# Weight blocks of four row groups by 512 columns, four PSUM banks open at once, and earlier gathers of the past, in an eight-core decoder step

## The chip, the cores and the metric

The kernel runs on all eight cores of one Trainium2 chip, one program on each. The metric is the device time in microseconds of the slowest core; a lower one is better. One execution was also recorded by the hardware profiler, and every row below comes from it. Engines are named as the profile names them: PE (TensorE, with PEld for its weight loads), DVE (VectorE), ACT (ScalarE), POOL (GpSimd) and SP (SyncE).

## What is computed

One layer of a hybrid decoder, in fp32, for a prompt of 512 rows and for 8 sample sequences of 8 new rows with a paged past of 512 rows. Cut to what matters here:

```
h = rmsnorm(x, g_mix);  z = h @ w_in + b_in           # 1024 x 8208 weights
aq, ak, av, af, mq, mk, mv, mi, mf, mo, cb, cc, cx, ga, gm, gc = split(z)
past_k, past_v, past_logf = cache[page_table]          # sample rows only
ya = softmax attention with decay sum(log_sigmoid(af)) # 8 heads x 64
ym = sigmoid(mo) * rmsnorm(mLSTM(mq, mk, mv, mi, mf))  # 4 heads x 128
yc = cb * causal_conv3(cc * cx)
x += (sig(ga)*(ya @ w_oa) + sig(gm)*(ym @ w_om) + sig(gc)*(yc @ w_oc)) @ w_o
h2 = rmsnorm(x);  ua, ub = split(h2 @ w_up)            # 1024 x 2 x 2816
x += (silu(causal_conv3(ua) + b) * ub) @ w_down        # 2816 x 1024
x += sigmoid(rmsnorm(x) @ w_ple_gate) * (p @ w_ple);   y = rmsnorm(x)
```

## The kernel before

**Division.** Each core owns 64 prompt rows (with a few rows of halo for the convolutions) and one sample sequence. Keys and values of the prompt (kinds `ak`, `av`, `mk`, `mv`, listed in `KV`) are computed by every core for all 520 rows, in two halves of 260; every other product is for a core's own 74 to 78 rows.

**Jobs.** A *job* is one column tile of 128 columns of one product (for a `KV` kind, one half of the rows), over its whole depth: 8 row groups of 128 for most kinds, 4 for `oa`, `om`, `oc`, 22 for `down`. `JOBS` lists them in the order ak, aq, av, cc, cx, cb, gc, oc, mk, mq, mv, mo, ga, oa, gm, om, wo, then ua and ub in turn, two tiles of each, then emb, down and pg. A job accumulates in PSUM bank `job % SLOTS` of four, and starts when the result of job-4 has been taken out of that bank. `product` (L1034 to L1108) computes one job. Only `down` opens two banks and walks its blocks (`down_pair`, L1110).

**Weights.** SP streams them from HBM in blocks of 1 MB into a ring of five (`RING`, issue at L615). Block n is issued once block n-5 has been used for the last time. A block of before is 2 column tiles by 8 row groups, so each contiguous run in HBM is 256 columns, 1 KB; `oa`, `om` and `oc` have 4 tiles by 4 groups, with runs of 2 KB. Blocks of `w_in` are read at the pitch of that matrix, 32,832 bytes, and a partition takes 8 successive rows of it.

**Splitting.** fp32 products that must be exact are made from two parts of the weight: `w_hi` = the weight rounded (ACT, L781, four buffers) and a remainder `w_lo` or `w_lob` = weight minus `w_hi`, 128x1024 each. The remainder is computed on POOL (L669) for the first two and for every even one of the `PAIRED` kinds, on DVE (L1427) otherwise. Both `ring` and `w_hi` are in SBUF. PE takes `w_hi` first (L1053, L1054, L1074) and then the remainder (L1057, L1079). Kinds `ua`, `wo`, `oa`, `om`, `oc`, `emb`, `down` and `pg` take the ring directly (L1104, L1120).

**Steps.** All other work of the layer is cut into named steps, tied by `behind` and `after` to the end of a job; each engine runs its share when it comes to that job. At the start: `past_rows` (DVE turns the page table into the row numbers `idx`, L1455) and `past` (POOL gathers `l_past`, `k_c`, `v_c` by indirect DMA, four instructions each, L689 to L697, then loads `m` and `c_st`, L699 and L700) stand behind the fourth job; `gates` (PE, L1139 to L1141) behind the fifth needs `ws_lo`, which POOL makes in `gate_rest` (L682); `forget_turn` (PE, L1148) behind the eighth needs `l_past`. The constants come in two loads: `ident` (128 columns, from ACT's queue at the very start) and the rest of `cst`, about 958 KB, which SP issues behind its third weight block. `idx` needs the column `row` of the second.

**ConvFFN.** For each `ua` tile DVE takes the result out of PSUM (`u_f`, L1683 and L1684) and makes the convolution (`y_f`, L1688 to L1690), ACT makes `s_f`, POOL `yr_f` (L749). For each `ub` tile DVE makes `rest`, `t_f` and `hid` (L1694 to L1696).

## Time and profile before

| | us |
|---|---|
| median of 3 runs | 514.88 (512.02 to 516.43) |
| the profiled execution | 512.87 |
| its span, slowest core (core 3) | 511.1 |
| spans of all cores | 504.9, 485.6, 497.1, 511.1, 494.3, 502.9, 506.2, 494.2 |
| mean granted clock of core 3 | 0.92 of full speed |

The span runs from a core's first to its last instruction. Times are in microseconds; a row's idle time stands in brackets with what ended it. PE's sequence is the job list, so a wait of PE can be placed by its line: L1148 is the first use of the gathered log forget values, L1079 a remainder in a `PAIRED` job. DVE, ACT and POOL run in their own program order.

### The profile page before, as it was taken

The numbers are of one execution on the slowest core, as the hardware profiler recorded it, in microseconds if no ns is written. First come the engines' busy times: TensorE is split into PE (matmuls) and PEld (weight loads), VectorE is DVE, ScalarE is ACT, GpSimd is POOL, SyncE is SP. The second block draws the span as 40 slices with busy tenths as digits, with TensorE's granted clock in tenths as the row PEclk, the third lists the DMA queues.
The fourth block names the chain that finished last, engine by engine and source line by source line (L and its number), as shares of the span: only waits on it lengthen the run. The fifth ranks groups of instructions, "written<-read, shape, count | busy, mean of one in ns | idle before, by whom it ended". The sixth has DMA issues, their size and how long they took to land.

```text
span 511.1 us, 9216 instructions; the slowest of 8 cores (485.6 to 511.1 us)
## 1 busy us (share of the span) xinstructions
PE 435.5 (85%) x3646; PEld 399.5 (78%) x3646; DVE 223.4 (44%) x525; ACT 198.4 (39%) x423; POOL 151.8 (30%) x132
## 2 busy tenths in 40 slices
PE   3399607999799999979999986499888887999995
PEld 2299607998474679979999686499888787899995
DVE  3340304336862236262242365153888888600034
ACT  6233702258462323362482252316443332311132
POOL 9041580047231001300294024301454554300001
PEclk9789866999899999989997979599989999999998
DMA  7773448757473379314456265899998998688931
GB/s 206 95 119 95 121 110 271 193 99 156 149 222 127 66 136 220 98 57 141 129 130 207 54 173 137 251 276 295 292 285 254 280 290 266 228 253 274 304 102 23
DMA packets 83631, 91.79 MB, mean 180 GB/s; under 512 B 2646, under 2 KB 78675, under 8 KB 83584
## 3 DMA queue, kind: packets, MB, share of 16 engines
q1 hardware_dynamic: 81732, 88.18, 61.2%
q0 software_dynamic: 1712, 2.95, 3.5%
q8 instruction: 29, 0.48, 0.4%
q14 instruction: 14, 0.11, 0.1%
q10 hardware_dynamic: 144, 0.07, 0.1%
HBM read 90.02 MB, written 1.17 MB: 178 GB/s over the span
## 4 chain that ended last, share of the span: by engine, by line
PE 47%; DMA 21%; DVE 15%; ACT 7%; issue 5%; SPq 3%; POOL 1%; ACTq 0%; DVEq 0%; POOLq 0%
PE psum L1104 9%; DMA ring<-in_w_in 9%; DMA cst<-in_cst 8%; PE psum L1120 8%; PE psum L1053 4%; PE psum L1054 4%; DVE t_f L1695 4%; PE psum L1057 4%; DMA l_past<-in_cache_logf,idx 4%; PE psum L1074 3%; DVE w_lob L1427 3%; SPq L615 2%; ACT w_hi L781 2%; PE psum L1079 2%; DVE y_f L1688 1%
## 5 line engine op out<-in xcount | busy, mean ns | idle before, releaser
L669 POOL TENSOR_TENSOR w_lob<-ring,w_hi 128x1024 bf16<-128x1024 f32 x35 | 86.5, 2472 | 181.8 <-ACT w_hi L781 103.5
L781 ACT ACTIVATE w_hi<-ring 128x1024 fp32r<-128x1024 f32 x86 | 90.3, 1054 | 43.9 <-DMA ring<-in_w_in 43.8
L1053 PE MATMUL psum<-a_hi,w_hi 128*128 128x260 f32 x256 | 66.3, 294 | 7.8 <-ACT w_hi L781 7.8
L1074 PE MATMUL psum<-h_two,w_hi 128*128 128x208 f32 (+1 forms) x384 | 60.9, 306 | 8.9 <-ACT w_hi L781 8.9
L1054 PE MATMUL psum<-a_lo,w_hi 128*128 128x260 f32 x256 | 65.2, 290 | 0.0
L1074 PEld LDWEIGHTS psum<-h_two,w_hi 128*128 128x128 f32 x384 | 53.4, 214 | 13.4 <-issue 13.3
L1104 PE MATMUL psum<-a_own,ring 128*128 128x112 f32 x480 | 59.6, 285 | 0.0
L1104 PEld LDWEIGHTS psum<-a_own,ring 128*128 128x128 f32 x480 | 58.0, 201 | 0.0
L1053 PEld LDWEIGHTS psum<-a_hi,w_hi 128*128 128x128 f32 x256 | 50.3, 196 | 8.3 <-ACT w_hi L781 8.0
L1427 DVE TENSOR_TENSOR w_lob<-ring,w_hi 128x1024 bf16<-128x1024 f32 x35 | 46.3, 1323 | 12.0 <-ACT w_hi L781 11.9
L1054 PEld LDWEIGHTS psum<-a_lo,w_hi 128*128 128x128 f32 x256 | 50.2, 196 | 0.0
L1120 PE MATMUL psum<-hid,ring 128*128 128x112 f32 (+1 forms) x352 | 39.8, 275 | 0.0
L1057 PE MATMUL psum<-a_hi,w_lo 128*128 128x260 f32 x256 | 36.7, 287 | 3.5 <-DVE w_lo L1427 3.5
L1120 PEld LDWEIGHTS psum<-hid,ring 128*128 128x128 f32 x352 | 39.6, 192 | 0.1
L1057 PEld LDWEIGHTS psum<-a_hi,w_lo 128*128 128x128 f32 x256 | 33.6, 193 | 3.7 <-DVE w_lo L1427 3.7
L841 ACT ACTIVATE rest<-psum,cols 128x76 f32<-128x76 f32 (+1 forms) x48 | 15.4, 321 | 53.6 <-PE psum L1079 53.6
L1079 PE MATMUL psum<-h_b,w_lob 128*128 128x78 bf16 x384 | 24.9, 213 | 5.8 <-DVE w_lob L1427 4.2
L1427 DVE TENSOR_TENSOR w_lo<-ring,w_hi 128x1024 fp32r<-128x1024 f32 x14 | 17.1, 1221 | 23.5 <-PE psum L1057 18.7
L749 POOL TENSOR_TENSOR yr_f<-y_f,rstd 128x74 f32<-128x74 f32 x22 | 17.3, 786 | 32.8 <-DVE y_f L1690 32.8
L818 ACT ACTIVATE s_f<-y_f 128x74 f32<-128x74 f32 x22 | 5.9, 267 | 54.4 <-DVE y_f L1690 54.4
L1695 DVE SCALAR_TENSOR_TENSOR t_f<-s_f,yr_f 128x74 f32<-128x74 f32 x22 | 24.5, 1114 | 0.0
L1074 PE MATMUL psum<-a_two,w_hi 128*128 128x208 f32 (+1 forms) x176 | 24.3, 281 | 0.0
(365 smaller groups left out, 647.9 us busy)
## 6 DMA issues: line engine op xcount, KB each, us to landing
ring<-in_w_in SPq DMA_DIRECT2D x32, 1024.0 KB, 19.6
ring<-in_w_up SPq DMA_DIRECT2D x22, 1024.0 KB, 6.9
ring<-in_w_down SPq DMA_DIRECT2D x8, 1024.0 KB, 6.4
ring<-in_w_o SPq DMA_DIRECT2D x4, 1024.0 KB, 11.8
ring<-in_w_ple_gate SPq DMA_DIRECT2D x4, 1024.0 KB, 6.9
ring<-in_w_down SPq DMA_DIRECT2D x4, 768.0 KB, 5.9
xs<-in_xp SPq DMA_DIRECT2D x4, 512.0 KB, 7.0
ring<-in_w_oc SPq DMA_DIRECT2D x2, 1024.0 KB, 11.2
```

The costliest lines, as they stand in the source:

```text
L669: pool.tensor_tensor(low_part(t), source_tile(t), w_hi[:, t % HI_BUFS].bitcast(F32), ALU.subtract).then_inc(lo_pool, 1)
L749: pool.tensor_tensor(yr_f[:, i % 4, :], y_f[:, i % 4, :], rstd[:, 2:NB], ALU.mult).then_inc(yr_ready, 1)
L781: act.activation(w_hi[:, t % HI_BUFS], source_tile(t), ACT.Copy).then_inc(hi_ready, 1)
L1053: pe.matmul(dst, w_hi[:, t % HI_BUFS, k, :], a_hi[:, k, cols_], start=(k == 0), stop=False)
L1054: pe.matmul(dst, w_hi[:, t % HI_BUFS, k, :], a_lo[:, k, cols_], start=False, stop=False)
L1057: last = pe.matmul(dst, w_lo[:, t % 2, k, :], a_hi[:, k, cols_], start=False, stop=(k == depth - 1))
L1074: pe.matmul(bank[:, 0:n], w_hi[:, t % HI_BUFS, k, :], two[:, 2 * k * wide:2 * k * wide + n], start=(k == 0), stop=False)
L1079: last = pe.matmul(bank[:, 0:wide], w_lob[:, t % LO_ROOMS, k, :], one[:, k, :], start=False, stop=(k == depth - 1))
L1104: last = pe.matmul(bank[:, 0:w], weight(job, k), moving[:, k * n:k * n + w], start=(k == 0), stop=(k == depth - 1))
L1120: last = pe.matmul(psum[:, (job + j) % SLOTS, 0:w], ring_tile(m, kt, tiles)[:, k - k0, j * P:(j + 1) * P], hidden[:, k * NC:k * NC + w], s ...
L1427: dve.tensor_tensor(low_part(t), source_tile(t), w_hi[:, t % HI_BUFS].bitcast(F32), ALU.subtract).then_inc(lo_dve, 1)
L1695: link(dve.scalar_tensor_tensor(t_f[:, i % 4, :], s_f[:, i % 4, :], 1.0, yr_f[:, i % 4, :], ALU.add, ALU.mult))
```

## The change

**Blocks and jobs.** `stream` now makes groups of four column tiles. A block is 4 tiles by 4 row groups: again 1 MB, with contiguous runs of 512 columns, 2 KB. A group of depth 8 has two blocks, m0 and m1; `down` has two groups with six blocks each; the last two tiles of `ua` and of `ub` stay as one block of 2 tiles by 8 groups. `PARTS` lists pairs of job and block: the four open jobs take m0 one after the other, then m1 one after the other. So all four end within the last four half jobs, and the work tied to their ends comes together. A `KV` group has eight jobs: four of them take m0 and m1, then the next four take m0 and m1 again.

**Remainders.** A unit of `w_hi` or of a remainder is still 128x1024, now two tiles by four groups, and there are 86 as before. Which engine makes it goes by the same rule. Where it stands in an engine's program (`HI_AT`, `LO_AT`) is worked out from the first part that needs it and from when its buffer comes free. A new semaphore `part_done` is counted where a block or a unit ends inside a job.

**The past.** `past_rows` and `past` move from behind the fourth job to behind the first. The column `row` moves beside `ident` into the early load, and `idx` waits for that. `forget` on DVE takes over the wait for the rest of `cst`. The last transposes of the input use a bank of their own.

```diff
+def group(kind, i0, n, depths):
+    first, j0 = len(blocks), len(jobs)
+    k0 = 0
+    for kt in depths:
+        blocks.append((kind, i0, n, k0, kt))
+        k0 += kt
...
+        at_once = 4
+        for j in range(j0, len(jobs), at_once):
+            for m in mine:
+                for job in range(j, min(j + at_once, len(jobs))):
+                    parts.append((job, m))
...
-        cols("ua", b)
-        cols("ub", b)
+        group("ua", 4 * g, 4, (4, 4))
+        group("ub", 4 * g, 4, (4, 4))
...
+    need_ = first_needing(UNIT_FIRST[t_])
+    HI_JOB[t_] = min(max(first_done(UNIT_LAST[t_ - HI_BUFS]) if t_ >= HI_BUFS else 0, need_ - AHEAD), need_)
+    LO_AT.setdefault(min(max(HI_JOB[t_] + 1, first_done(UNIT_LAST[LO_BEFORE[t_]]) if LO_BEFORE[t_] >= 0 else 0), need_), []).append(t_)
...
+behind(at("ak", 0, 0), ("past_rows",), ("past",))
-behind(at("ak", 1, 1), ("past_rows",), ("past",))
...
     parts["ident"] = np.eye(P)
+    parts["row"] = np.arange(P)[:, None]
...
-            return k if k < KD - 1 else 1
+            return k
...
-                sp.dma_start(cst[:, P:ncst], d["cst"][:, P:ncst]).then_inc(cst_in, 16)
+                sp.dma_start(cst[:, P + 1:ncst], d["cst"][:, P + 1:ncst]).then_inc(cst_in, 16)
...
-                    return w_in[:, :, o:o + tiles * P]
+                    return w_in[:, k0:k0 + kt, o:o + tiles * P]
...
+                passed(sp, LAST_PART[n - RING])
...
-                dve.wait_ge(cst_in, 16)
+                dve.wait_ge(ident_in, 16)
                 dve.tensor_scalar(idx[:], pages[:], float(PAGE), c("row"), ALU.mult, ALU.add).then_inc(idx_ready, 1)
...
+                dve.wait_ge(cst_in, 16)
                 dve.scalar_tensor_tensor(lsg[:], gs[:], 0.0, ge[:], ALU.min, ALU.subtract).then_inc(lsg_ready, 1)
```

POOL in the first key group, before: the remainder of the gate weights (`ws_lo`) comes first, then the twelve gathers and two loads.

```order
L669 TENSOR_TENSOR w_lo<-ring,w_hi 128x1024 [waits hi_ready]
L682 TENSOR_TENSOR ws_lo<-ws,ws_hi 128x768 [waits wshi_ready]
L689 DMA l_past<-in_cache_logf,idx 128x8 [waits zeroed,idx_ready]
L689 DMA l_past<-in_cache_logf,idx 128x8 x3
L694 DMA k_c<-in_cache_k,idx 128x512 [waits xt_done]
L694 DMA k_c<-in_cache_k,idx 128x512 x3
L697 DMA v_c<-in_cache_v,idx 128x512 x4
L699 DMA m_131<-in_m_st 4x1
L700 DMA c_st<-in_C_st 128x4x128
```

After, the same stretch (line numbers are those of the changed kernel):

```order
L695 TENSOR_TENSOR w_lo<-ring,w_hi 128x1024 [waits hi_ready]
L715 DMA l_past<-in_cache_logf,idx 128x8 [waits zeroed,idx_ready]
L715 DMA l_past<-in_cache_logf,idx 128x8 x3
L720 DMA k_c<-in_cache_k,idx 128x512 [waits xt_done]
L720 DMA k_c<-in_cache_k,idx 128x512 x3
L723 DMA v_c<-in_cache_v,idx 128x512 x4
L725 DMA m_131<-in_m_st 4x1
L726 DMA c_st<-in_C_st 128x4x128
L708 TENSOR_TENSOR ws_lo<-ws,ws_hi 128x768 [waits wshi_ready]
```

`ws_lo` has moved behind all the gathers and both loads.

POOL in the ConvFFN, before, two periods of two tiles each:

```order
L669 TENSOR_TENSOR w_lob<-ring,w_hi 128x1024 [waits gemm_done,hi_ready]
L749 TENSOR_TENSOR yr_f<-y_f,rstd 128x74 [waits psum_free2,fconv_done]
L749 TENSOR_TENSOR yr_f<-y_f,rstd 128x74 [waits psum_free3,fconv_done]
L669 TENSOR_TENSOR w_lob<-ring,w_hi 128x1024 [waits gemm_done,hi_ready]
L749 TENSOR_TENSOR yr_f<-y_f,rstd 128x74 [waits psum_free2,fconv_done]
L749 TENSOR_TENSOR yr_f<-y_f,rstd 128x74 [waits psum_free3,fconv_done]
```

After, one period of four tiles:

```order
L775 TENSOR_TENSOR yr_f<-y_f,rstd 128x74 [waits psum_free0,fconv_done]
L695 TENSOR_TENSOR w_lob<-ring,w_hi 128x1024 [waits part_done,hi_ready]
L695 TENSOR_TENSOR w_lob<-ring,w_hi 128x1024 [waits gemm_done,hi_ready]
L775 TENSOR_TENSOR yr_f<-y_f,rstd 128x74 [waits psum_free1,fconv_done]
L775 TENSOR_TENSOR yr_f<-y_f,rstd 128x74 [waits psum_free2,fconv_done]
L775 TENSOR_TENSOR yr_f<-y_f,rstd 128x74 [waits psum_free3,fconv_done]
```

The two remainders of a period of four now follow each other directly, behind the first tile's `yr_f`; the other three follow both.

DVE in the same place, before, from the remainder it makes itself (the first tile's convolution is ahead of it) to the end of the first `ub` tile:

```order
L1427 TENSOR_TENSOR w_lob<-ring,w_hi 128x1024
L1683 TENSOR_TENSOR u_f<-psum,rstd_m 128x66
L1684 TENSOR_TENSOR u_f<-psum,rstd_m 128x8
L1688 TENSOR_SCALAR y_f<-u_f,cols 128x74
L1689 SCALAR_TENSOR_TENSOR y_f<-u_f,cols,y_f 128x74
L1690 SCALAR_TENSOR_TENSOR y_f<-u_f,cols,y_f 128x74
L1694 TENSOR_TENSOR rest<-psum,rest 128x74
L1695 SCALAR_TENSOR_TENSOR t_f<-s_f,yr_f 128x74
L1696 SCALAR_TENSOR_TENSOR hid<-rest,t_f 128x74
```

After, from its first remainder of the period to its second:

```order
L1438 TENSOR_TENSOR w_lob<-ring,w_hi 128x1024
L1695 TENSOR_TENSOR u_f<-psum,rstd_m 128x66
L1696 TENSOR_TENSOR u_f<-psum,rstd_m 128x8
L1700 TENSOR_SCALAR y_f<-u_f,cols 128x74
L1701 SCALAR_TENSOR_TENSOR y_f<-u_f,cols,y_f 128x74
L1702 SCALAR_TENSOR_TENSOR y_f<-u_f,cols,y_f 128x74
L1695 TENSOR_TENSOR u_f<-psum,rstd_m 128x66
L1696 TENSOR_TENSOR u_f<-psum,rstd_m 128x8
L1700 TENSOR_SCALAR y_f<-u_f,cols 128x74
L1701 SCALAR_TENSOR_TENSOR y_f<-u_f,cols,y_f 128x74
L1702 SCALAR_TENSOR_TENSOR y_f<-u_f,cols,y_f 128x74
L1438 TENSOR_TENSOR w_lob<-ring,w_hi 128x1024
```

The convolutions of the second and third tile now stand between DVE's two remainders, and every `rest`, `t_f` and `hid` behind those of the fourth.

## Rows read from the trace of the kernel before

**Rows 1.** The page's first section: busy time of each engine, share of the span, instructions.
```profile
PE 435.5 (85%) x3646; PEld 399.5 (78%) x3646; DVE 223.4 (44%) x525; ACT 198.4 (39%) x423; POOL 151.8 (30%) x132
```

**Rows 2.** Busy time of each engine by stretch; the first row says what the columns are.
```profile
core 3: us, PE busy (x) PEld busy (x) DVE busy (x) ACT busy (x) POOL busy (x), PEclk, DMA share, GB/s
57.00:80.00 23.00, 6.48 (x36) 5.88 (x36) 3.52 (x4) 5.31 (x7) 17.75 (x16) 0.66 0.49 128
110.00:190.00 80.00, 75.20 (x568) 53.77 (x567) 38.95 (x88) 40.99 (x89) 22.93 (x9) 0.96 0.55 136
300.00:330.00 30.00, 17.62 (x151) 16.69 (x150) 13.77 (x29) 8.93 (x19) 9.98 (x6) 0.73 0.68 181
360.00:447.00 87.00, 74.70 (x717) 71.44 (x716) 70.21 (x187) 29.53 (x74) 41.04 (x32) 0.96 0.89 270
```

**Rows 3.** Waits of PE over the span: us in total, times, longest.
```profile
PE psum L1079 <- DVE w_lob L1427: 14.4, 12, 3.1
PE psum L1074 <- ACT w_hi L781: 8.9, 2, 6.0
PE psum L1053 <- ACT w_hi L781: 7.8, 1, 7.8
PE psum L1057 <- DVE w_lo L1427: 3.5, 1, 3.5
```

**Rows 4.** Timeline of PE at its first weights: start, us, [idle before].
```profile
25.51 0.58 PE L1053 MATMUL psum<-a_hi,w_hi 128*128 128x260 f32 x1 [7.76 <-ACT w_hi L781]
```

**Rows 5.** Waits of all engines from 30 to 80 us.
```profile
DVE idx L1455 <- DMA cst<-in_cst: 15.7, 1, 15.7
```

**Rows 6.** The first two remainders on POOL (the rows for line L669).
```profile
L669 POOL TENSOR_TENSOR w_lo<-ring,w_hi x2: 2361/2368/2376, 25.5 to 29.6; 128x1024 fp32r<-128x1024 f32 x2
```

**Rows 7.** Timeline of POOL from 40 to 74 us.
```profile
40.43 1.84 POOL L682 TENSOR_TENSOR ws_lo<-ws,ws_hi 128x768 fp32r<-128x768 f32 x1 [8.50 <-ACT ws_hi L873]
56.15 1.75 POOL L689 DMA_INDIRECT l_past<-in_cache_logf,idx  x1 [13.87 <-DVE idx L1455]
72.19 0.87 POOL L700 DMA_DIRECT2D c_st<-in_C_st  x1
```

**Rows 8.** Timeline of ACT: the rounding of the second weight block's first tile.
```profile
37.66 1.06 ACT L781 ACTIVATE w_hi<-ring 128x1024 fp32r<-128x1024 f32 x1 [4.82 <-DMA ring<-in_w_in]
```

**Rows 9.** Timeline of PE: the gate products, and the first use of the gathers.
```profile
42.91 0.28 PE L1139 MATMUL psum<-a_hi,ws_hi 128*96 128x260 f32 x1
...
79.15 1.04 PE L1148 MATMUL psum<-cst,l_past 128*40 128x128 f32 x4 [16.48 <-DMA l_past<-in_cache_logf,idx]
```

**Rows 10.** Issues on the page: form, count, KB each, us to landing.
```profile
ring<-in_w_in SPq DMA_DIRECT2D x32, 1024.0 KB, 19.6
ring<-in_w_oc SPq DMA_DIRECT2D x2, 1024.0 KB, 11.2
```

**Rows 11.** Issues from 211 to 220 us: one block of w_in alone.
```profile
ring<-in_w_in SPq DMA_DIRECT2D x1, 1024.0 KB, 22.7
```

**Rows 12.** Timeline of the ConvFFN, one period of two tiles and the next's start.
```profile
386.31 3.77 PE L1104 MATMUL psum<-a_own,ring 128*128 128x112 f32 x32
388.63 2.38 POOL L669 TENSOR_TENSOR w_lob<-ring,w_hi 128x1024 bf16<-128x1024 f32 x1 [1.02 <-ACT w_hi L781]
388.92 2.18 DVE L1695 SCALAR_TENSOR_TENSOR t_f<-s_f,yr_f 128x74 f32<-128x74 f32 x1
391.29 0.22 DVE L1683 TENSOR_TENSOR u_f<-psum,rstd_m 128x66 f32<-128x66 f32 x1
392.31 0.30 DVE L1690 SCALAR_TENSOR_TENSOR y_f<-u_f,cols,y_f 128x74 f32<-128x74 f32 x1
393.80 0.46 PE L1079 MATMUL psum<-a_b,w_lob 128*128 128x76 bf16 x8 [1.25 <-DVE w_lob L1427]
394.09 3.77 PE L1104 MATMUL psum<-a_own,ring 128*128 128x112 f32 x32
```

**Rows 13.** Timeline of DVE beside two remainders of POOL back to back.
```profile
126.35 2.32 DVE L1518 TENSOR_TENSOR cx<-cx,cst 128x4 f32<-128x4 f32 x1
```

More of the change, by code:

```diff
@@ new lines, in stream @@
+    for kind in ("ak", "aq", "av", "cc", "cx", "cb"):
+        group(kind, 0, 4, (4, 4))
+    for g in range(2):
+        group("gc", 4 * g, 4, (4, 4))
+    for g in range(2):
+        group("oc", 4 * g, 4, (WT,))
+    for kind in ("mk", "mq", "mv", "mo"):
+        group(kind, 0, 4, (4, 4))
+    for g in range(2):
+        group("ga", 4 * g, 4, (4, 4))
+    for g in range(2):
+        group("oa", 4 * g, 4, (WT,))
+    for g in range(2):
+        group("gm", 4 * g, 4, (4, 4))
+    for g in range(2):
+        group("om", 4 * g, 4, (WT,))
@@ L111 @@
+    for g in range(2):
+        group("wo", 4 * g, 4, (4, 4))
+    for g in range(FT // 4):
+        group("ua", 4 * g, 4, (4, 4))
+        group("ub", 4 * g, 4, (4, 4))
+    group("ua", FT - 2, 2, (KD,))
+    group("ub", FT - 2, 2, (KD,))
+    group("emb", 0, KD, (PT,))
+    for g in range(2):
+        group("down", 4 * g, 4, (4, 4, 4, 4, 4, 2))
+    for g in range(2):
+        group("pg", 4 * g, 4, (4, 4))
+    return blocks, jobs, parts
+BLOCKS, JOBS, PARTS = stream()
 NJ = len(JOBS)
 JOB_AT = {job[:3]: c for c, job in enumerate(JOBS)}
-LAST_USE = {n: c for c, job in enumerate(JOBS) for n in job[3]}
@@ L115 @@
-DOWN_PART = {n: c for c, n in enumerate(n for n, block in enumerate(BLOCKS) if block[0] == "down" and block[3] + block[4] < FT)}
 DEPTH = {"oa": WT, "om": WT, "oc": WT, "emb": PT, "down": FT}
 SLOTS = 4
+DONE_PART = {job: n for n, (job, _) in enumerate(PARTS)}
+LAST_PART = {m: n for n, (_, m) in enumerate(PARTS)}
 GATES = ("gc", "ga", "gm", "mo")
@@ L1035, in _, with part @@
             last.then_inc(xt_done, 1)
-            def product(job):
+            def part(n):
+                job, m = PARTS[n]
                 kind, i, a, blocks = JOBS[job]
+                _, i0, tiles, k0, kt = BLOCKS[m]
                 depth = DEPTH.get(kind, KD)
+                ks = range(k0, k0 + kt)
+                done = DONE_PART[job] == n
                 bank = psum[:, job % SLOTS]
-                if job >= SLOTS:
+                if k0 == 0 and job >= SLOTS:
                     evicted(pe, job - SLOTS)
@@ L1075, in product @@
                     if norms is not None:
+                        pe.wait_ge(alo_ready, norms + KD)
                         pe.wait_ge(ab_ready, norms + KD)
                     low_ready(pe, t)
-                    for k in range(depth):
-                        last = pe.matmul(bank[:, 0:wide], w_lob[:, t % LO_ROOMS, k, :], one[:, k, :], start=False, stop=(k == depth - 1))
-                    last.then_inc(gemm_done, 1)
-                    return
-                moving = {"oa": ya, "om": h_m, "oc": yc, "wo": merged, "ua": a_own, "emb": p_t, "down": hid, "pg": a_own}[kind]
@@ L1096, in product @@
-                for m in blocks:
-                    landed(pe, m)
-                for k in range(depth):
-                    if kind == "down" and i == 0:
-                        evicted(pe, at("ub", min(k + 1, FT - 1)))
-                    if arrives:
-                        pe.wait_ge(arrives[0], arrives[1] + min(k + 1, KD - 1))
-                    w = STREAM if k < depth - 1 else n
-                    last = pe.matmul(bank[:, 0:w], weight(job, k), moving[:, k * n:k * n + w], start=(k == 0), stop=(k == depth - 1))
@@ L1127, in constants @@
+                if done:
+                    last.then_inc(gemm_done, 1)
+                    run_steps(mine, job)
+                elif n in MARKED:
+                    last.then_inc(part_done, 1)
             def constants():
@@ L1376, in _ @@
                     "mem_norm": mem_norm, "own_rows": own_rows, "norm": norm, "embed_rows": embed_rows, "ffn_last": ffn_last}
-            for job in range(NJ):
-                if JOBS[job][0] != "down":
-                    product(job)
-                elif JOBS[job][1] % 2 == 0:
-                    down_pair(job)
-                run_steps(mine, job)
+            for n in range(len(PARTS)):
+                part(n)
             pe.wait_ge(flast_out, 6)
```

218 lines of the change are left out of this document (92 added, 126 removed).

## The prediction

> **What bounds the kernel now.** I read the page's first section, then the busy time by stretch, then PE's waits and the timelines around the longest of them. PE is busy for 85% of the span and DVE, the next, for 44% [rows 1], so the time is PE's work plus the holes in it. By stretch [rows 2], PE is nearly full from 110 to 190 us; it is busy for 6.5 of the 23 us from 57 to 80, for 17.6 of the 30 us from 300 to 330, and for 74.7 of the 87 us of the ConvFFN. The waits of PE and one row of its timeline [rows 3, 9] name the holes: 16.5 us for the gathered `l_past`, 3.5 us for a remainder just ahead of it, 7.8 us for the first weights, 8.9 us for weights in the gm groups, and 14.4 us in twelve waits for remainders that DVE makes, most of them in the ConvFFN. A hole costs more than its length: the granted clock was 0.66 from 57 to 80 us and 0.73 from 300 to 330, against 0.96 in the full stretches [rows 2].
>
> The changed kernel issues the same matmuls, and as many remainders. It can win only in the holes, and lose where it opens new ones. I sum against the profiled execution (span 511.1, time 512.9 us); the median of three is 2.0 us above that, which I leave as spread.
>
> **The past.** `idx` waited 15.7 us for the large constants table [rows 5]. The first gather started at 56.15 us, and PE reached its use at 62.7 (79.15 - 16.48) and stood until 79.15, which is 23 us from the first gather to its use [rows 7, 9]. Now `idx` needs only the early load. POOL must first finish its two remainders, at 29.6 + 2.4 = 32.0 us [rows 6]; from there 23 us lead to 55 us, ahead of 62.7. So the 16.5 us wait goes whole.
>
> Something is late in its place. The twelve gathers and two loads hold POOL from 56.15 to 72.19 + 0.87 = 73.06, so 16.9 us [rows 7]. Before, `ws_lo` (1.84 us) stood ahead of them and was done at 42.3, and PE began the gate products at 42.91 [rows 7, 9]. Now `ws_lo` is behind them: 32.0 + 16.9 + 1.8 = 50.7 us. PE waits 7.8 us there, and everything of its program behind the gate products with it. The 3.5 us wait for a remainder that came later falls inside this wait, as its block lands while PE stands. Net: -16.5 - 3.5 + 7.8 = -12.2 us. If the gathers were issued more slowly, the new wait would grow one for one; if `ws_lo` came no later than now, the gain would be 20.
>
> **First blocks.** PE waited 7.76 us for the first block, until 25.51 [rows 4]. The bounds are 0 (it lands as before) and 7.8. A block of `w_in` takes 19.6 us in the median and took 22.7 us even when it was the only one issued in 9 us; `w_oc`, with 2 KB runs, took 11.2 [rows 10, 11]. If the time goes by the number of runs, a block with half as many takes half. I take half of the wait, -4, since the input and the small loads share these first microseconds. Against it, the second block is now needed after four half jobs instead of four whole ones. Before, its first tile was rounded at 37.66 us, after a wait [rows 8]; from 25.51, four half jobs are over near 33. That is +5 if it lands as before and 0 if twice as fast; I take +2. Together the head gives -14 (bounds -20 and -7).
>
> The Trainium skill speaks against the gain in landing. Its page "DMA: Bandwidth & Descriptors", section "Latency and other measured facts", says that the rate of a copy depends on the pitch between the partitions' rows in HBM and falls at large powers of two, and that a pad of a few hundred bytes does not help. A partition here starts 8 x 32,832 bytes = 256 KB + 512 B behind the one before it, in both kernels; by that rule the blocks keep their times and the head gives -7. The row that bears on it is the 22.7 us of a lone block, which fits either reading.
>
> **The gm groups.** The two waits of 8.9 us [rows 3] are for blocks still landing. Bounds: 0 if landing stays, and about -11 with the lower clock behind the wait; I take -6, again half.
>
> **Bursts in attention and memory.** All four jobs of a group now end within four half jobs. A half job of a split product takes (7.78 - 3.77 - 1.25) / 4 = 0.69 us, from one period of the ConvFFN (386.31 to 394.09), its direct part and its hole [rows 12]. In groups of the `PAIRED` kinds, the fourth remainder is DVE's and stands behind taking out the group's first job; PE needs it one and a half half jobs later, 1.2 us. Taking out takes some 1.0 and the remainder 1.2 (estimate: 1.25 us of hole for it [rows 12]), so it is about 1.1 late. Six such groups lie in attention and six in memory: 6.6 us each at most, where DVE is not late anyway. Beside this, remainders of POOL back to back hold DVE: an operation on four columns took 2.32 us behind them [rows 13]. Against it, PE has single attention steps in between that give time. I take +6 for attention (0 to +15) and +4 for memory (0 to +8).
>
> **The ConvFFN.** This is the largest term. Two tiles take 7.78 us now, so four take 15.56 [rows 12]. While POOL made a remainder of 2.38 us, DVE's `t_f`, with two operands in SBUF, took 2.18 us and ended with it [rows 12]; by [rows 13], remainders back to back let one such operation through between them. In the new order, from a group's start:
> - the four `ua` jobs end at 4.7, 5.7, 6.6 and 7.5 us (7.54 for four). DVE takes out tile 0 and makes its convolution in 1.3 us (391.29 to 392.61 [rows 12]), then its first remainder, until 7.3;
> - POOL makes `yr_f` of tile 0, held by that remainder until 7.5, then its two remainders, until 9.9 and 12.3. PE, with `ub` open at 7.5, waits for the first, nearly 2 us;
> - DVE's convolution of tile 1 is held: its last two operations have two SBUF operands; one gets through at 9.9, one at 12.3. Only then come tile 2, the second remainder (14.3 to 15.5) and taking tile 3 out of its bank (15.9);
> - the fourth `ub` job needs that bank. From 15.9, five half jobs of 0.69 remain: the period ends at 19.4.
>
> That is 3.8 us more than 15.56, in five groups +19; without the holding, the same reckoning gives 15.7 and the sum +1. The rows show the holding twice, so I take +17. Bounds +1 and +22.
>
> **Tail.** The last four pg jobs and the norms behind them end in a burst; before, they were spaced. No row prices this; between 0 and +5 (some ten DVE operations of 0.3 us [rows 12] that lay beside PE and now lie behind it, and half as much again), I take +3. `down`, `wo` and the `oa`, `oc`, `om` groups change only in order: nothing.
>
> **Sum.** 512.9 - 14 - 6 + 6 + 4 + 17 + 3 = 522.9.
>
> **The rivals.**
> - *The loads get no faster* (the pitch rule would do this). Head -7, then the av blocks, now uncovered by the old 16.5 us wait, cost +2; gm 0; the rest as above: 512.9 - 7 + 2 + 30 = 538. For it: the lone block of 22.7 us. Against: `w_oc`'s 11.2 us. Chance 0.25.
> - *The loads get fully relieved, the ConvFFN still pays.* Head -19, gm -9, the rest +30: 515, no change. Chance 0.2.
> - *Faster.* DVE is not held in the ConvFFN, because POOL's remainders fall beside operations that read PSUM. Then the period is 15.7 us (+1 in all), the bursts cost 4; with relieved loads 512.9 - 28 + 5 = 490, with loads halfway 500. It decides from the point where the period of four tiles stays under about 16.5 us. Against it: POOL's two remainders have 4.8 us to hold a DVE that has five operations to do for each tile. Chance 0.2.
>
> **How the numbers follow.** The forecast has 0.35, and about 514 to 534 as its own range. Sorting the cases by 1%, which is about what a measurement of this kernel can tell from no change: slower 0.35 + 0.25 less a little, faster 0.2 and a little, same 0.2. The range reaches down to 498, into the faster case, and up to 545, past the case of unchanged loads with bursts at their upper ends.
>
> **What would show it.** In the changed profile: no PE wait on `l_past`; a PE wait at the gate products on `ws_lo`, some 8 us; `w_in` blocks landing in about 12 to 15 us instead of 19.6; the first weight matmul near 21 us; in the ConvFFN four-tile periods near 19 us, with PE waiting twice in each, for POOL's first remainder and for DVE to empty the fourth bank, and DVE's `y_f` rows of 2 us where 0.3 stood. The forecast fails if the blocks land as slowly as before (538), or if the periods stay near 15.6 us.

## The result, and the profile after

The changed kernel takes 557.31 us in the median (552.29 to 568.33, 10 runs), the kernel before 511.78 (507.75 to 516.43, 10 runs). The ratio is 1.089, with a 95% interval of 1.084 to 1.095. The forecast was 523, with a range of 498 to 545: the sign was right, the size was not. In some executions one die or all cores run slower than in the others; medians and ranges count every execution, ratios and intervals leave those out. The profiled execution of the changed kernel took 561.6 us, its slowest core (core 3 again) 559.7.

The first section of the page of the changed kernel, and the waits of PE in its span, beside [rows 1] and [rows 3]:

```profile
PE 471.1 (84%) x3646; PEld 432.2 (77%) x3646; DVE 227.1 (41%) x525; ACT 201.5 (36%) x423; POOL 155.5 (28%) x132
```

```profile
PE psum L1105 <- DVE u_f L1696: 14.3, 10, 2.0
PE psum L1111 <- DVE w_lob L1438: 12.9, 7, 3.5
PE psum L1111 <- POOL w_lob L695: 11.2, 5, 3.7
PE psum L1154 <- POOL ws_lo L708: 8.9, 1, 8.9
PE psum L1085 <- ACT w_hi L807: 8.7, 2, 4.5
...
PE psum L1105 <- ACT w_hi L807: 2.7, 1, 2.7
```

The first row holds the main finding. The same 3646 matmuls keep PE busy for 471.1 us where it was 435.5. Of the 48.6 us by which the span grew, 35.6 are matmuls that took longer, and only 13.0 are time in which PE stood. In the median of the eight cores, busy time grew by 31.6 us (433.1 to 464.7) and idle time by 16.2 (68.0 to 84.2). The longer matmuls are the clock: busy time times mean granted clock is 435.5 x 0.92 = 401 us before and 471.1 x 0.864 = 407 after, so the work is the same within 2%. The largest waits are those that the prediction named: `u_f` (DVE empties a bank late), POOL's remainder, `ws_lo`. The wait for `l_past` is gone. Of the 16.7 us that PE waited for `w_hi`, which comes from a freshly landed block, 11.4 are left (8.7 and 2.7), 8.7 of them at the first and the second block.

The busy time by stretch, with the columns of [rows 2]: the gate stage, attention, the gm groups, the ConvFFN.

```profile
core 3: us, PE busy (x) PEld busy (x) DVE busy (x) ACT busy (x) POOL busy (x), PEclk, DMA share, GB/s
57.00:80.00 23.00, 16.22 (x108) 15.76 (x109) 2.52 (x3) 7.83 (x12) 8.72 (x6) 0.72 0.37 123
117.00:190.00 73.00, 66.17 (x459) 43.97 (x459) 38.40 (x79) 35.99 (x80) 19.24 (x8) 0.95 0.56 155
322.00:343.00 21.00, 17.37 (x161) 16.69 (x162) 12.53 (x30) 8.10 (x20) 9.60 (x8) 0.84 0.80 205
373.00:482.50 109.50, 84.03 (x643) 80.76 (x642) 70.46 (x174) 28.06 (x60) 41.86 (x31) 0.74 0.57 185
```

The granted clock of the ConvFFN was 0.96 and is 0.74. Its DMA share was 0.89 and is 0.57, and none of PE's waits there is for a block.

To see where the time went, I took the end of the last matmul of each stage from every core's trace and the median over the eight cores. `start` is the first weight matmul, `end` the last of the job list; the rest are lengths in us, and the columns go by the job order (cc-oc is attention, mk-mo memory, ua,ub the ConvFFN):

```
                start  to l_past   aq    av  cc-oc  mk-mo  ga,oa  gm,om   wo  ua,ub  rest    end
before           26.1     48.5    7.7  23.2   77.1   72.9   47.8   23.1  14.2   86.5  68.5  495.6
after            19.6     50.5   13.0  24.7   82.2   78.6   53.4   20.8  14.3  116.8  70.0  543.9
e1_ffn_pairs     19.4     52.0   13.5  24.8   82.2   78.3   54.7   20.6  14.3   91.4  70.9  522.1
e2_ffn_dve       22.9     47.3   13.7  24.5   82.5   77.9   54.6   20.7  14.3  110.0  67.3  535.7
e3_gate_first    19.3     39.9   15.4  24.3   82.6   77.9   55.1   22.8  16.0  118.2  67.6  539.1
e4_one_open      19.6     53.7   14.2  24.2   82.8   82.3   46.7   24.8  14.3   99.6  65.6  527.8
e5_short_pool    20.8     51.1   14.0  24.7   82.7   77.8   54.6   20.7  14.3   91.7  67.8  520.2
e6_lo_early      20.6     49.0   13.2  24.8   82.5   78.3   54.3   20.2  14.3  103.7  67.5  528.4
e7_before_past   26.4     43.8    8.2  25.1   86.4   72.8   45.2   26.7  14.3   87.4  68.7  505.0
e8_.._split      26.6     32.6   12.4  28.9   78.7   73.3   46.4   22.7  14.3   86.4  68.5  490.8
e9_1k_runs       24.0     47.1   14.2  24.5   84.6   77.4   53.7   20.5  14.3  116.1  71.5  547.9
e10_hybrid       22.3     38.6   11.2  23.7   77.8   74.8   49.1   23.0  14.3   87.2  67.6  489.6
e11_two_open     23.1     38.2   14.8  23.1   78.2   73.8   51.7   20.1  14.3   87.9  67.4  492.6
e12_two_open_4   20.7     38.3   13.1  23.2   78.0   76.3   53.3   21.6  14.3   91.4  67.6  497.8
```

After against before: start -6.5, the way to `l_past` +2.0, aq +5.3, av +1.5, attention +5.1, memory +5.7, ga and oa +5.6, gm and om -2.3, ConvFFN +30.3, rest +1.5.

One period of four tiles in the ConvFFN, from the timeline of the changed kernel, beside [rows 12]:

```profile
410.80 8.82 PE L1134 MATMUL psum<-a_own,ring 128*128 128x112 f32 x64
...
419.57 4.66 POOL L695 TENSOR_TENSOR w_lob<-ring,w_hi 128x1024 bf16<-128x1024 f32 x2
419.68 2.29 DVE L1700 TENSOR_SCALAR y_f<-u_f,cols 128x74 f32<-128x74 f32 x1
421.97 0.31 PE L1111 MATMUL psum<-a_b,w_lob 128*128 128x76 bf16 x4 [1.87 <-POOL w_lob L695]
422.01 2.31 DVE L1701 SCALAR_TENSOR_TENSOR y_f<-u_f,cols,y_f 128x74 f32<-128x74 f32 x1
424.36 0.30 DVE L1702 SCALAR_TENSOR_TENSOR y_f<-u_f,cols,y_f 128x74 f32<-128x74 f32 x1
424.57 0.22 DVE L1695 TENSOR_TENSOR u_f<-psum,rstd_m 128x66 f32<-128x66 f32 x1
...
424.92 1.18 PE L1105 MATMUL psum<-a_two,w_hi 128*128 128x208 f32 x4 [1.96 <-DVE u_f L1696]
...
427.07 0.22 DVE L1695 TENSOR_TENSOR u_f<-psum,rstd_m 128x66 f32<-128x66 f32 x1
...
427.42 1.18 PE L1105 MATMUL psum<-a_two,w_hi 128*128 128x208 f32 x4 [1.05 <-DVE u_f L1696]
...
428.68 1.11 PE L1105 MATMUL psum<-a_two,w_hi 128*128 128x208 f32 x4
429.60 0.48 PE L1111 MATMUL psum<-a_b,w_lob 128*128 128x76 bf16 x4
429.88 1.11 PE L1105 MATMUL psum<-a_two,w_hi 128*128 128x208 f32 x4
...
433.46 7.78 PE L1134 MATMUL psum<-a_own,ring 128*128 128x112 f32 x64
```

POOL's two remainders take 4.66 us. DVE's `y_f` of the second tile stands beside them, two operations of 2.3 us where 0.3 is their time, and the third bank is emptied at 424.6. PE waits 1.87, 1.96 and 1.05 us. From the second of these waits on, a half job takes 1.20 us (428.68 to 429.88) instead of 0.69: PE runs near the lower of its two clock levels, 1.2 GHz, for the last six half jobs. The four `ua` jobs at the start of this period stood behind six such half jobs of the period before and took 8.82 us, where 7.54 is two times 3.77 [rows 12]. This period took 22.7 us (410.80 to 433.46), against 15.6 before.

### The profile page after: what moved, and what is told of

Same layout as the page of the kernel before. It is cut to its first block, busy times and chain, and to the rows that moved or that the text cites. A ratio compares the mean times of both kernels' runs of the same rounds, so it can differ in the third digit from the quotient of the medians.

```text
span 559.7 us, 9226 instructions; the slowest of 8 cores (541.7 to 559.7 us)
## 1 busy us (share of the span) xinstructions
PE 471.1 (84%) x3646; PEld 432.2 (77%) x3646; DVE 227.1 (41%) x525; ACT 201.5 (36%) x423; POOL 155.5 (28%) x132
## 4 chain that ended last, share of the span: by engine, by line
PE 50%; DVE 14%; ACT 5%; issue 2%; DMA 1%; DVEq 0%; POOLq 0%; POOL 0%; ACTq 0%
PE psum L1134 18%; PE psum L1105 9%; DVE w_lob L1438 3%; PE psum L1085 3%; PE psum L1086 3%; PE psum L1111 3%; PE psum L1089 3%; DVE y_f L1700 2%; DVE y_f L1701 2%; ACT w_hi L807 2%; DMA ring<-in_w_up 1%; PE psum L1326 1%; PE psum L1339 1%; PE psum L1239 1%; PE psum L1331 1%
## 5 line engine op out<-in xcount | busy, mean ns | idle before, releaser
L695 POOL TENSOR_TENSOR w_lob<-ring,w_hi 128x1024 bf16<-128x1024 f32 x35 | 87.2, 2498 | 169.2 <-PE psum L1089 96.4
L1085 PE MATMUL psum<-a_hi,w_hi 128*128 128x260 f32 x256 | 70.2, 302 | 8.7 <-ACT w_hi L807 8.7
L1105 PE MATMUL psum<-h_two,w_hi 128*128 128x208 f32 (+1 forms) x384 | 72.4, 316 | 3.7 <-ACT w_hi L807 2.7
L1086 PE MATMUL psum<-a_lo,w_hi 128*128 128x260 f32 x256 | 68.9, 298 | 0.0
L1105 PEld LDWEIGHTS psum<-h_two,w_hi 128*128 128x128 f32 x384 | 57.6, 214 | 9.1 <-issue 4.6
L1105 PE MATMUL psum<-a_two,w_hi 128*128 128x208 f32 (+1 forms) x176 | 42.6, 385 | 14.3 <-DVE u_f L1696 14.3
L1105 PEld LDWEIGHTS psum<-a_two,w_hi 128*128 128x128 f32 x176 | 35.4, 282 | 15.9 <-DVE u_f L1696 15.9
L1089 PE MATMUL psum<-a_hi,w_lo 128*128 128x260 f32 x256 | 44.0, 296 | 1.2 <-POOL w_lo L695 1.2
L1111 PE MATMUL psum<-h_b,w_lob 128*128 128x78 bf16 x384 | 33.5, 215 | 13.0 <-DVE w_lob L1438 12.9
L1089 PEld LDWEIGHTS psum<-a_hi,w_lo 128*128 128x128 f32 x256 | 37.5, 201 | 1.8 <-POOL w_lo L695 1.8
L1111 PEld LDWEIGHTS psum<-h_b,w_lob 128*128 128x128 bf16 x384 | 20.0, 108 | 15.3 <-DVE w_lob L1438 14.2
```

The costliest lines, as they stand in the source:

```text
L695: pool.tensor_tensor(low_part(t), source_part(t), high_part(t).bitcast(F32), ALU.subtract).then_inc(lo_pool, 1)
L1085: pe.matmul(dst, high[:, k - k0, j * P:(j + 1) * P], a_hi[:, k, cols_], start=(k == 0), stop=False)
L1086: pe.matmul(dst, high[:, k - k0, j * P:(j + 1) * P], a_lo[:, k, cols_], start=False, stop=False)
L1089: last = pe.matmul(dst, low[:, k - k0, j * P:(j + 1) * P], a_hi[:, k, cols_], start=False, stop=(k == depth - 1))
L1105: pe.matmul(bank[:, 0:w], high[:, k - k0, j * P:(j + 1) * P], two[:, 2 * k * wide:2 * k * wide + w], start=(k == 0), stop=False)
L1111: last = pe.matmul(bank[:, 0:wide], low[:, k - k0, j * P:(j + 1) * P], one[:, k, :], start=False, stop=(k == depth - 1))
```

## The experiments

Each was timed beside the kernel before on the same chip. A ratio is to that kernel beside it, since the medians of that kernel on the chips used lay between 511 and 518 us.

**e1: the ConvFFN put back to pairs.**

```diff
-        group("ua", 4 * g, 4, (4, 4))
-        group("ub", 4 * g, 4, (4, 4))
+        group("ua", 2 * g, 2, (KD,))
+        group("ub", 2 * g, 2, (KD,))
...
```

> The changed kernel with the ConvFFN alone put back: ua and ub in groups of two tiles, one block of 2 tiles by 8 row groups each, everything else as changed. From the two traces the ConvFFN holds 31.8 of the 46 us lost on core 3 (441.0 - 354.6 before, 482.7 - 364.5 after). If the loss there comes from the grouping by four, periods return to 7.8 us for two tiles and the time falls from 557 by 28 to 34 us, to about 525; the granted clock from the first ua to the last ub returns from 0.75 to about 0.96. If the loss is a lower clock that came with the kernel as a whole, the clock there stays near 0.75 and the time above 540.

Measured: 536.53 us, ratio 1.062 (1.034 to 1.090). The ConvFFN fell from 116.8 to 91.4 us. The grouping by four costs 25 of its 30 us. The other 5 stay; e11 and e12 put 3.5 of them down to the placement of the remainders. The granted clock from 380 to 440 us came back to 0.91, not to the 0.96 of before, and the time fell by less than the 28 to 34 us expected (21 by the medians, on two chips).

**e2: all ub remainders on DVE.**

```diff
-(UNITS[t][0] in PAIRED and t % 2 == 0)]
+(UNITS[t][0] in PAIRED and UNITS[t][0] != "ub" and t % 2 == 0)]
```

> The changed kernel with one edit: all remainders of ub are made on DVE, none on POOL. DVE gets 11 x 2.4 us saved from POOL as about 22 x 1.2 us of its own, so it has more to do, 13.5 us in a period of four tiles. Theory 1 (POOL's two remainders back to back hold DVE's y_f operations, the fourth bank is emptied late, and PE waits at half clock): the 2.3 us y_f rows become 0.3 us, the period falls from 22.3 to 16 or 17 us, the time to 525 to 535. Theory 2 (four open banks and the burst alone do it, whoever makes the remainders): DVE is now later still, the period stays at 22 or grows, the time is 557 or more.

Measured: 548.36 us, ratio 1.086 (1.065 to 1.107); ConvFFN 110.0 us. Neither theory met its number. DVE's timeline in this run:

```profile
413.76 0.30 DVE L1702 SCALAR_TENSOR_TENSOR y_f<-u_f,cols,y_f 128x74 f32<-128x74 f32 x1
413.98 3.61 DVE L1438 TENSOR_TENSOR w_lob<-ring,w_hi 128x1024 bf16<-128x1024 f32 x3
417.51 0.21 DVE L1695 TENSOR_TENSOR u_f<-psum,rstd_m 128x66 f32<-128x66 f32 x1
```

The holding is gone (`y_f` 0.30), but three remainders of DVE's own now stand between the first tile and the second's bank. What counts is how long DVE is kept from the next finished bank, whether POOL keeps it or its own program does.

**e5: POOL's ub remainders short.**

```diff
+                if UNITS[t][0] == "ub":
+                    low, part_, high = low[:, 0:1, 0:P], part_[:, 0:1, 0:P], high[:, 0:1, 0:P]
```

> The changed kernel with the work of POOL's ub remainders cut: each covers 128 of its 1024 columns, so the low part of those weights is left out of the result, while every instruction, its order and its semaphores stay. Theory 1 (POOL's two remainders back to back hold DVE for 4.7 us in each period of four, and this makes the fourth bank late): the period falls from 22.3 to 16 or 17 us and the ConvFFN from 117 to 88 to 93 us, the time to about 531. Theory 2 (DVE's own order, with its two remainders and all four convolutions between a finished tile and the empty bank, is enough): PE still waits for the banks, the period stays at 19 or more, the ConvFFN above 102 us.

Measured: 530.53 us, ratio 1.035 (1.026 to 1.045); ConvFFN 91.7 us, inside theory 1's range. With the order, the four open banks and the instruction count kept, the work of these remainders alone is worth 25 us. The clock came back with it. The stretch from 380 to 440 us on core 3, of the changed kernel first, then of e5:

```profile
380.00:440.00 60.00, 48.45 (x359) 46.84 (x359) 34.43 (x99) 17.33 (x37) 17.91 (x17) 0.72 0.53 178
```

```profile
380.00:440.00 60.00, 53.14 (x485) 51.21 (x485) 39.00 (x137) 22.39 (x47) 16.93 (x25) 0.91 0.84 269
```

In the median of the eight cores, the ConvFFN of the changed kernel has 18.1 us more of PE busy time than before and 13.0 more idle; e5 has 6.2 more busy and 1.4 less idle.

DVE's `y_f` of a second tile took 0.41 us beside a short remainder:

```profile
412.61 0.41 DVE L1703 TENSOR_SCALAR y_f<-u_f,cols 128x74 f32<-128x74 f32 x1
413.05 0.41 DVE L1704 SCALAR_TENSOR_TENSOR y_f<-u_f,cols,y_f 128x74 f32<-128x74 f32 x1
```

The cut takes away two things at once, the holding of DVE and PE's own wait for POOL (11.2 us in all in the changed kernel). It shows their sum, not each.

**e6: ub remainders placed one job earlier.**

```diff
-    LO_AT.setdefault(min(max(HI_JOB[t_] + 1,
+    LO_AT.setdefault(min(max(HI_JOB[t_] + (0 if UNITS[t_][0] in ("ub",) else 1),
```

> The changed kernel with one edit to the order: remainders of ub are placed at the job at which their high part is made, not one job later. POOL's two then come ahead of the first tile's yr_f, and DVE's ahead of taking out the first and third tile. Same work, same blocks, same four open banks. If the loss in the ConvFFN comes from where the remainders stand between the finished ua tiles and the ub jobs, POOL's are done at about 6.3 us of a period, before ub begins at 7.5, the period falls to 15.6 to 17 us and the ConvFFN from 117 to about 90 us, the time to about 530. If four open banks as such cost it, the period stays above 19 us.

Measured: 546.90 us, ratio 1.063 (1.053 to 1.072); ConvFFN 103.7 us. A move in the order wins 13 of the 30 us, half of what was expected. PE's waits in its ConvFFN are for `u_f` alone:

```profile
PE psum L1105 <- DVE u_f L1696: 11.6, 9, 2.9
```

POOL is on time now; the third and fourth bank are still emptied behind two convolutions and a remainder of DVE, and that remainder itself waited 1.3 us for its high part (core 3).

**e4: one job open at a time, same blocks.**

```diff
-        at_once = 4
+        at_once = 4 if kind == "down" else 1
```

> The changed kernel with the same blocks of 4 tiles by 4 row groups (2 KB runs), but each job runs through both of its blocks before the next starts; four banks are open at once only in down. Jobs end evenly spaced again, in the ConvFFN too. Theory 1 (the 2 KB runs are good and what costs is the four jobs that end together): gm and start keep their gain, ConvFFN near 88 us instead of 118, attention and memory stages as before; with the gates still behind the gathers the time is 505 to 518. Theory 2 (a block of four tiles is given back to the stream too late, so that loads starve with only five in the ring): waits on ring blocks appear, and the time stays above 530.

Measured: 540.14 us, ratio 1.071 (1.056 to 1.086). The first theory missed: ga and oa fell to 46.7 us and the ConvFFN to 99.6, but memory rose to 82.3, and gm and om lost their gain (24.8). The second has its sign: in this run ACT, which makes the high parts, waited 24.5 us for blocks of `w_up` in six waits, where it waited 0.9 in the changed kernel, and the time stayed above 530. A unit of remainder holds half of the depth for two tiles, so a job that runs through both blocks also needs two units at once, and PE waits for them; the run does not separate the two causes:

```profile
PE psum L1111 <- POOL w_lob L695: 15.7, 8, 3.6
PE psum L1111 <- DVE w_lob L1438: 15.3, 8, 5.9
```

**e11 and e12: two jobs open for these products, four for keys and values, ConvFFN in pairs, `ws_lo` ahead of most gathers.** The last two lines of the edit are in e11 only.

```diff
-        at_once = 4
+        at_once = 4 if kind in KV + ("down",) else 2
...
-AHEAD = 4
+AHEAD = 3
```

> Blocks of w_in as changed (4 tiles by 4 row groups, 2 KB runs), key and value groups with four banks open, but every product that needs a remainder for each tile has only two banks open: two jobs run through m0 and m1, then the next two. Units of remainders keep their shape of two tiles by four groups, each used for 1.4 us as before. ConvFFN in pairs of tiles as before, ws_lo right behind the gathers of l_past, remainders placed as before. Theory 1 (what costs is the number of banks open at once, not the block shape): the stages aq, cx, mq, mo and ga return to 7.7, 9.1, 11.8, 6.5 and 35.4 us of the kernel before (13.0, 14.0, 14.2, 8.1 and 38.8 in the changed one), ConvFFN 86 us, and with the faster landing the time is 3 to 5% under before, 492 to 502. Theory 2 (a unit of two tiles by four groups is late by itself, whatever is open): these stages stay at the changed kernel's values and the time is no better than before.

> The run before this one with one number changed: high parts and remainders are placed four jobs ahead, as in the changed kernel, and not three. In the ConvFFN in pairs, e1 had this placement and took 91 us where the kernel before takes 86. If the placement does that, the ConvFFN takes 91 us here and 86 in the run before this one, and the time is 5 us longer. If the 5 us came from something else in e1, both take the same.

Measured: e11 508.93 us, ratio 0.995 (0.986 to 1.004); e12 514.20 us, ratio 1.011 (0.999 to 1.023). e11 missed the 492 to 502 us of its first theory. With two banks open, the same blocks and units take 78.2 us in attention and 73.8 in memory, against 82.2 and 78.6 with four and 77.1 and 72.9 before, so the block shape costs little there. But e11 changes the placement too, and e12, with the placement of the changed kernel, tells the two apart: attention stays at 78.0, so there the open banks make 4 of the 5 us; memory is at 76.3, so the banks make some 2 of its 6 us and the placement as much. ga and oa stay at 51.7 in e11 and 53.3 in e12, so the banks are not what made them long. aq stays at 14.8 and 13.1; it is as long in e3 and e8, and its cause stays open. The ConvFFN takes 87.9 us in e11 and 91.4 in e12: the placement four jobs ahead costs 3.5 of the 5 us left over in e1. PE's idle time there is the same in both (13.8 and 13.0 us in the median), its mean granted clock 0.98 and 0.92: this loss shows as clock alone.

**e3: `ws_lo` behind the gathers of `l_past` only.** POOL's program in `past` is cut behind the four `l_past` gathers; the rest follows `gate_rest`.

```diff
-            mine = {"past": past, ..., "own_columns": gate_rest}
+            mine = {"past": past, ..., "own_columns": gate_then_kv}
```

> The changed kernel with one edit on POOL: the four gathers of l_past stay behind the first job, but ws_lo is made next, and the gathers of k_c and v_c and the loads of m and c_st follow it. Theory 1 (the 8.9 us wait at the gate products is POOL's program order, and it also costs clock): PE does not wait for ws_lo, or under 1 us; the time falls by 9 to 12 us, to about 547. Theory 2 (the wait only covers weights that land late, or the later wait for lsg): it is replaced by another wait in the same stretch, and the time stays within 3 us of 557.

Measured: 553.26 us (549.40 to 559.45) beside 511.10 for the kernel before; too scattered for an interval. In the profile the way to `l_past` fell from 50.5 to 39.9 us, by 10.6 where 9 to 12 were expected. At the end 4.8 of them are left. The rest went in gm, om and wo (+3.7), aq (+2.4) and ga and oa (+1.7).

**e7 and e8: the second part of the change alone, on the kernel before.** e7 moves the gathers and the column `row` as the change does; e8 also puts `ws_lo` behind the `l_past` gathers only.

> The kernel before with the second part of the change alone: gathers behind the first key job, the column row in the early load, ws_lo behind all gathers; blocks and jobs as before. By the changed trace: the 16.5 us wait for l_past goes, and a wait of about 8 us for ws_lo comes, with a lower clock behind it. Gates are reached at 43.9 us here and ws_lo is done near 51. Expected 5 to 10 us faster than before. If the gathers slow the weight blocks behind them, the gain is under 3 us.

> As the run before this one, but on POOL ws_lo follows the four gathers of l_past at once, and the gathers of k_c and v_c and the loads of m and c_st come behind it. ws_lo is done at about 42 us, so PE does not wait for it. Expected 13 to 18 us faster than before, 495 to 499. If the wait for ws_lo only covered something else that is late, it is no more than 3 us faster than the run before this one.

Measured: e7 520.85 us (516.29 to 532.54, 4 runs), e8 520.57 us (506.63 to 528.31, 5 runs), beside 515.50 (510.91 to 516.84, 7 runs) for the kernel before. e7 shows no gain, where 5 to 10 us were expected. e8 is too scattered for a verdict on the 13 to 18 expected of it: its median is above the kernel before, its fastest run below all seven of that kernel. In the profile of e8 the head is 15.4 us shorter (26.6 + 32.6 against 26.1 + 48.5), then aq and av take 41.3 us instead of 30.9, and 4.8 us of the gain reach the end. The waits of PE over the span, core 4, say for what:

```profile
PE psum L1059 <- ACT w_hi L787: 17.5, 2, 10.8
```

This is the first matmul of a key or value job. The wait of 10.8 us is the one for the first weights; the other, of 6.7, ends at 78.3 us, at the start of av, and is for a block of `w_in` with 1 KB runs. I take it that the old wait for `l_past` had covered it; no run shows this by itself, nor what made aq longer.

**e9: the changed kernel with each block of w_in in two loads of 256 columns.**

```diff
+                if kind in IN_COL:
+                    for e in range(2):
+                        sp.dma_start(ring_tile(n, kt, tiles)[:, :, e * 2 * P:(e + 1) * 2 * P], source(n)[:, :, e * 2 * P:(e + 1) * 2 * P]).then_inc(w_landed[n % RING], 16)
...
```

> The changed kernel with each block of w_in loaded by two DMAs of 256 columns each, so 1 KB runs as before at the same pitch; same blocks, same order of work, everything else as changed. In the changed trace w_in blocks land in 8.9 us in the median against 19.6 before. Theory 1 (the number of runs sets how fast w_in comes): landing returns to 16 to 22 us, waits for ring blocks return at the start, in av and in gm, and the time grows from 557 to 575 or more. Theory 2 (the pitch between partitions sets it, or the blocks landed sooner only because they were asked for at other moments): landing stays near 9 us and the time within 5 us of 557.

Measured: 562.53 us, ratio 1.102 (1.085 to 1.119). Issues of `w_in` on the page of the kernel, of the changed one first, then of e9:

```profile
ring<-in_w_in SPq DMA_DIRECT2D x32, 1024.0 KB, 8.9
```

```profile
ring<-in_w_in SPq DMA_DIRECT2D x64, 512.0 KB, 12.4
```

These two rows are of different cores, and two halves are under way at a time. From the issue of the first half to the landing of the second, the eight cores have medians of 10.6 to 14.9 us, 12.7 in the middle; a whole block took 8.1 to 12.1 (9.9) in the changed kernel and 15.7 to 20.5 (17.9) before. So the same runs of 1 KB, at the same pitch and as many for each MB, bring back about a third of the difference; what the rest is (the shape of the block, the moment at which it is asked for, one load or two), no run here shows. The landing lies below the 16 to 22 us of theory 1. The first weights came 4.4 us later, but the waits expected in av and gm did not return, and the time grew by some 5 us where 18 or more were expected (the intervals of the two ratios overlap): the changed kernel has so many other holes that it hardly needs fast loads.

**e10: what paid, kept.** ak, av, mk and mv in groups of four; all other products in pairs over the full depth; ConvFFN and placement as before; POOL as in e3.

> A version meant to keep what paid: ak, av, mk and mv in groups of four tiles with 2 KB runs and four banks open, early gathers of l_past with ws_lo right behind them, and every other product in pairs of tiles over the full depth as before, with remainders placed as before. If the losses of the changed kernel lie in the groups of four of the products that need a remainder for each tile, and in the ConvFFN above all, these stages return to their times before (ConvFFN 86 us) while the start keeps 26.1 to 19.6 us and the head its 10 to 15 us: about 12 us faster than before, 496 to 504. If the key and value groups of four cost as much as they bring, or other late blocks of w_in take the gain, it is within 4 us of before.

Measured: 513.35 us beside 518.35, ratio 0.989 (0.977 to 1.000). The head is 13.7 us shorter than before; the ConvFFN is back at 87.2. The gain that reaches the end is 6 us in the profile: aq, ga and oa give back 5, memory 2. It is the fastest kernel of the study by its ratio, at the edge of what can be told from no change, and below the 12 us expected.

## Why the prediction was wrong

**The step that failed for most of the miss: all matmuls were priced at one clock.** The sum says for the bursts "a half job of a split product takes (7.78 - 3.77 - 1.25) / 4 = 0.69 us", and for the ConvFFN "from 15.9, five half jobs of 0.69 remain: the period ends at 19.4". The waits were not larger than worked out: a period of 19.4 holds 19.4 - 7.54 - 8 x 0.69 = 6.3 us of them, and the trace has 4.9. But PE ran six half jobs at 1.20 us each from the second of them on, and the `ua` jobs behind took 1.3 us more, so the period is 22.7. Of the growth of the ConvFFN on core 3, PE's busy time is 17.6 us (75.1 from 354.6 to 441.0 before, 92.7 from 364.5 to 482.7 after) and its idle time 14.2. The term was +17 and is +30: right in mechanism, mis-sized by the clock. The prediction had said that "a hole costs more than its length" and had the rows for it, 0.66 and 0.73 in the two worst stretches, and then summed the new holes by length alone. Over the whole kernel, the sum put +10 us; idle time grew by 16.2 in the median core, and the 31.6 us of slower matmuls have no term in it.

**Within the ConvFFN, point by point.** POOL's two remainders directly behind each other: yes. DVE held: yes, but by the first two operations of `y_f` and not the last two; the first has only one tensor operand in SBUF. DVE came to the fourth bank at 15.5 us of a period by the sum, and at 16.3 in the trace (410.80 to 427.07). That is closer than the sum deserves: the slow `ua` jobs put 1.3 us in, and the sum has 2.0 us (12.3 to 14.3) for a convolution that its own row prices at 1.3. e5 shows that POOL's work makes 25 of the 30 us. e2 bounds it from the other side: taking POOL out and giving DVE its work wins only 7. It is the way from a finished tile to an empty bank that counts. How the 25 us divide between DVE being held and PE waiting for POOL, no run shows.

**The head: -14 was forecast, -4.5 came.** Right: the 16.5 us wait for `l_past` went whole; a wait for `ws_lo` of 8.9 us took its place (7.8 forecast); the first weights came 4 to 7 us sooner. On core 3 the head gave 5.9 us where 14.2 were forecast. Of the 8.3 missing, 4.2 are again the clock (PE busy for 37.9 us from its first weights to `l_past`, 33.7 before, for the same work), and 4.9 are waits: 4.5 us for the second block where 2 were taken, 8.9 for `ws_lo` where 7.8 were, and 1.2 for POOL's remainders where none was; the first weights gave 0.8 more than forecast. Wrong beside this was the step "POOL must first finish its two remainders, at 29.6 + 2.4 = 32.0 us". The rows of POOL, DVE and PE in the changed kernel:

```profile
35.03 2.38 POOL L695 TENSOR_TENSOR w_lo<-ring,w_hi 128x1024 fp32r<-128x1024 f32 x1 [10.20 <-ACT w_hi L807]
40.80 1.75 POOL L715 DMA_INDIRECT l_past<-in_cache_logf,idx  x1 [3.39 <-DVE idx L1466]
...
59.22 1.84 POOL L708 TENSOR_TENSOR ws_lo<-ws,ws_hi 128x768 fp32r<-128x768 f32 x1
```

```profile
39.34 0.42 DVE L1456 COPY cols<-psum 128x248 f32<-128x248 f32 x1 [15.31 <-PE psum L1147]
```

```profile
35.00 0.58 PE L1085 MATMUL psum<-a_hi,w_hi 128*128 128x260 f32 x1 [4.54 <-ACT w_hi L807]
...
61.12 0.53 PE L1154 MATMUL psum<-a_hi,ws_hi 128*96 128x260 f32 x1 [8.91 <-POOL ws_lo L708]
```

"Behind the first key job" is no longer early. With four jobs open, the first ends after five half jobs, and the fifth waited 4.5 us for the second block. Everything tied to that end slid with it: PE's transposes of the constants, DVE's `cols` and `idx` behind them, and the first gather, at 40.8 and not 32.0. POOL's second remainder, too, was now that of the second block, at 35.0. The gate products slid as well, to 52.2 us before their wait. So the new wait was of the size forecast, at a place 9 us later.

**The loads.** Half of the gain was taken; the landing gave all of it. Its median went from 19.6 to 8.9 us on core 3 (17.9 to 9.9 over the cores), so the rival in which the loads get no faster is out. The reason given, that "the time goes by the number of runs", holds for a third of it by e9; that the landing halved just as the runs did is in part luck. The Trainium skill's page "DMA: Bandwidth & Descriptors", section "Latency and other measured facts", ties the rate of a copy to the pitch between the partitions' rows. Here the pitch stayed and the landing halved, so the measurement decides against the pitch as the limit in this kernel. In gm and om only 2.3 of the 6 us came, as the remainders became late in turn.

**The bursts.** +6 and +4 were forecast for attention and memory. aq, av and attention took +11.9, memory with ga and oa +11.3. e11, with two open banks instead of four and the old placement, brought cc to oc and mk to mo back to within 1.1 us of before. By e12 the burst makes most of the loss in attention and less than half of that in memory; the placement, for which the sum has no term, makes as much there. What made aq and most of ga and oa longer, together some 9 us, stays open. The lateness of the fourth remainder was taken as 1.1 us; the largest waits for DVE's remainder were 3.5 us.

**The rivals.** The one on the other side, faster because DVE is not held, was decided against by the `y_f` rows. The one closest to the result, 538, has slow loads as its reason, and they did not come. None of them had the clock as a mechanism, and the range ended 12 us short. Neither of the two signs by which the forecast was to fail, slow blocks or periods of 15.6 us, appeared.

## What to carry to other kernels

Price a new wait of TensorE at two things: its length, and what the work behind it takes at the lower clock level; here the second was larger than the first, 35.6 us against 13.0. When accumulation is spread over all PSUM banks, every job ends late and in a burst, so look up each step that hangs on "the end of job n" and ask when that now is, and ask how long the engine that empties the banks is kept from each of them, by its own program or by another engine. Time won at the head is not time won at the end: it was 15.4 us shorter in e8, 13.7 in e10 and 13.3 in e11, and of this 4.8, 6.0 and 3.0 us were left at the last matmul, since stages behind it became longer.

## What the runs showed of the hardware

- A block of `w_in` of 1 MB landed in 9.9 us in runs of 2 KB and 17.9 us in runs of 1 KB at the same pitch (middle of eight cores), but in 12.7 us with runs of 1 KB as two loads in e9. `w_up`, at another pitch, took 6.0 and 6.9, and `w_oc`, whose blocks and runs did not change, 5.9 and 11.2: what else is under way counts too.
- PE did the same work in 435.5 us at a mean granted clock of 0.92 and in 471.1 us at 0.864. In the ConvFFN, waits of 1 to 2 us, three in a period of 22.7, went with a clock of 0.74 instead of 0.96.
- DVE's `tensor_scalar` on 128x74 in fp32, with one tensor operand in SBUF, took 2.29 us while POOL made its remainder, 0.32 otherwise. The Trainium skill's page "SBUF — State Buffer", section "Who interferes with whom", counts `tensor_scalar` among the operations that can take the ports shared with GpSimd, the later instruction waiting for the whole of the earlier one; the row agrees.
- The four gathers of `l_past` landed 18.3 us after issue in the kernel before and 4.9 us after issue in the changed one. Issued early but beside the slow blocks, in e7 and e8, they took 9 to 14 us (medians of cores 4 and 6). The issues of the changed kernel from 40 to 75 us:

```profile
l_past<-in_cache_logf,idx POOLq DMA_INDIRECT x4, 4.9
```
